# Decoder block with a hierarchical mixture of experts: down weights loaded and used by blocks of 512 output columns instead of by 128 rows

## The edit

The down piece of step 8+q now holds, for all 512 rows of an expert's `w_down`, the 512 output columns of block q. Its bytes are the same (1 MiB), but on each partition it is four runs of 512 float32 (2 KB) in place of one run of 2048 (8 KB). TensorE completes bank q in step 8+q, over four k inside the step, and `take_output` waits for that step's pieces in place of the semaphore `y_bank`, which goes away. For the last quad, scatter, adds and stores go block by block: `last_down` scatters block q-1 behind the matmuls of block q, into banks q and q+4 for the two halves of the tokens; `take_last` adds in that order; and the output is stored in four parts of 512 columns for all 256 tokens in place of two parts of 128 tokens with all columns.

```diff
--- before.py
+++ after.py
@@ -250,7 +250,7 @@
         piece_used, e_tanh, e_gate, e_act, e_tr, e_trout = map(
             sem, ("piece_used", "e_tanh", "e_gate", "e_act", "e_tr", "e_trout"))
 
-        y_bank, y_out, sc_bank, sc_out, x2_ok = map(sem, ("y_bank", "y_out", "sc_bank", "sc_out", "x2_ok"))
+        y_out, sc_bank, sc_out, x2_ok = map(sem, ("y_out", "sc_bank", "sc_out", "x2_ok"))
 
         dve_own, pool_own = map(sem, ("dve_own", "pool_own"))
 
@@ -431,7 +431,9 @@
                                  (gate_v if s < 4 else up_v)[:, ex, s % 4, :, :].rearrange("p a j f -> p (a j) f")
                                  ).then_inc(piece_landed[s % ROWS][e], 16)
                 else:
-                    sp.dma_start(slot, down_v[:, ex, s - 8, :].rearrange("p a d -> p (a d)")
+                    o = (s - 8) * 512
+                    sp.dma_start(slot.rearrange("p (k d) -> p k d", k=4),
+                                 down_v[:, ex, :, o:o + 512].rearrange("p a k d -> p (a k) d")
                                  ).then_inc(piece_landed[s % ROWS][e], 16)
 
             def load_quad(m, quad, first=False):
@@ -463,11 +465,11 @@
 
                 sp.wait_ge(sc_out, CREDIT + 8 * NQ * NPASS)
                 sp.nop()
-            for t in range(NT):
-
-                sp.wait_ge(sc_out, CREDIT + 8 * NQ - 4 * (NT - 1 - t))
-                sp.dma_start(out_v[:, t, :], x2[:, t, :]).then_inc(stored, 16)
-            sp.wait_ge(stored, 16 * NT)
+            for q in range(4):
+
+                sp.wait_ge(sc_out, CREDIT + 8 * NQ - 2 * (3 - q))
+                sp.dma_start(out_v[:, :, q * 512:(q + 1) * 512], x2[:, :, q * 512:(q + 1) * 512]).then_inc(stored, 16)
+            sp.wait_ge(stored, 16 * 4)
 
 
         @block.gpsimd
@@ -888,24 +890,26 @@
                     mm = nc.tensor.transpose(bank[7][:, f * P:(f + 1) * P], act_o[:, f * P:(f + 1) * P], ident[:, :])
                 mm.then_inc(e_tr, 1)
 
+            def down_block(m, q):
+
+                s = 8 + q
+                for k in range(4):
+                    for e in range(QE):
+                        if k == 0:
+                            wait_piece(m, s, e)
+                        o = k * P + e * CAP
+                        mm = nc.tensor.matmul(bank[q][e * CAP:(e + 1) * CAP, :], actT[:, o:o + CAP],
+                                              piece_slot[s % ROWS][:, e, k * 512:(k + 1) * 512],
+                                              start=(k == 0), stop=(k == 3))
+                        if k == 3:
+                            mm.then_inc(piece_used, 1)
+
             def down(m):
 
                 pe.wait_ge(e_trout, m + 1)
                 pe.wait_ge(sc_out, CREDIT + m * 8)
-                for k in range(4):
-                    s = 8 + k
-                    for q in range(4):
-                        for e in range(QE):
-                            if q == 0:
-                                wait_piece(m, s, e)
-                            o = k * P + e * CAP
-                            mm = nc.tensor.matmul(bank[q][e * CAP:(e + 1) * CAP, :], actT[:, o:o + CAP],
-                                                  piece_slot[s % ROWS][:, e, q * 512:(q + 1) * 512],
-                                                  start=(k == 0), stop=(k == 3))
-                            if q == 3:
-                                mm.then_inc(piece_used, 1)
-                        if k == 3 and q < 3:
-                            mm.then_inc(y_bank, 1)
+                for q in range(4):
+                    down_block(m, q)
 
             def scatter(m, n, i):
 
@@ -919,6 +923,25 @@
                         o = (NT * i + t) * P
                         nc.tensor.matmul(bank[q][:, :], hotT[:, o:o + P], y_sb[:, q * 512:(q + 1) * 512],
                                          start=True, stop=True).then_inc(sc_bank, 1)
+
+            def scatter_block(m, q):
+
+                pe.wait_ge(y_out, m * 4 + (q + 1))
+                for t in range(NT):
+                    o = (NT + t) * P
+                    nc.tensor.matmul(bank[q + 4 * t][:, :], hotT[:, o:o + P], y_sb[:, q * 512:(q + 1) * 512],
+                                     start=True, stop=True).then_inc(sc_bank, 1)
+
+            def last_down(m):
+
+                pe.wait_ge(e_trout, m + 1)
+                pe.wait_ge(sc_out, CREDIT + m * 8)
+                pe.wait_ge(e_act, m + 1)
+                for q in range(4):
+                    down_block(m, q)
+                    if q:
+                        scatter_block(m, q - 1)
+                scatter_block(m, 3)
 
             def group(n, following):
 
@@ -935,12 +958,13 @@
                     gather_rows(m + 2, n + 1, 0)
                     pe.wait_ge(g_raw, m * 4 + 12)
                 act_transposed(m + 1)
-                down(m + 1)
                 if following:
+                    down(m + 1)
                     gate(m + 2, 0)
-                scatter(m + 1, n, 1)
-                if following:
+                    scatter(m + 1, n, 1)
                     hot_transposed(n + 1)
+                else:
+                    last_down(m + 1)
 
             def moe_pass(ps):
                 gather_rows(ps * NQ, ps * NG, 0, isinstance(ps, int))
@@ -1726,15 +1750,16 @@
                 ve.wait_ge(g_hotT, n + 1)
                 v_.tensor_copy(hotT, bank[6][:, :]).then_inc(g_hotT_out, 1)
 
+            def take_block(m, q):
+
+                ve.wait_ge(piece_used, m * PIECES + (8 + q + 1) * QE)
+                cs = slice(q * 512, (q + 1) * 512)
+                v_.tensor_tensor(y_sb[:, cs], bank[q][:, :], gt2[:, cs], ALU.mult).then_inc(y_out, 1)
+
             def take_output(m):
 
                 for q in range(4):
-                    if q < 3:
-                        ve.wait_ge(y_bank, m * 3 + (q + 1))
-                    else:
-                        ve.wait_ge(piece_used, m * PIECES + PIECES)
-                    cs = slice(q * 512, (q + 1) * 512)
-                    v_.tensor_tensor(y_sb[:, cs], bank[q][:, :], gt2[:, cs], ALU.mult).then_inc(y_out, 1)
+                    take_block(m, q)
 
             def take_scatter(m):
 
@@ -1744,6 +1769,18 @@
                         ve.wait_ge(sc_bank, m * 8 + (4 * t + q + 1))
                         a = x2[:, t, q * 512:(q + 1) * 512]
                         v_.tensor_tensor(a, a, bank[q][:, :], ALU.add).then_inc(sc_out, 1)
+
+            def take_last(m):
+
+                ve.wait_ge(sc_out, CREDIT + m * 8)
+                take_block(m, 0)
+                for q in range(4):
+                    if q < 3:
+                        take_block(m, q + 1)
+                    for t in range(NT):
+                        ve.wait_ge(sc_bank, m * 8 + (2 * q + t + 1))
+                        a = x2[:, t, q * 512:(q + 1) * 512]
+                        v_.tensor_tensor(a, a, bank[q + 4 * t][:, :], ALU.add).then_inc(sc_out, 1)
 
             def take_rows(m):
 
@@ -1764,12 +1801,13 @@
                 up_half(m + 1)
                 if following:
                     take_rows(m + 2)
-                take_output(m + 1)
                 if following:
+                    take_output(m + 1)
                     gate_half(m + 2)
-                take_scatter(m + 1)
-                if following:
+                    take_scatter(m + 1)
                     take_hotT(n + 1)
+                else:
+                    take_last(m + 1)
 
             def moe_pass(ps):
                 one_hots(ps * NG, 0)
```

## The program it belongs to

```python
def hier_moe(h, w_group, b_group, w_expert, b_expert, w_gate_up, w_up, w_down):
    ...  # comb: weight of each token for each expert, non-zero for the chosen two
    out = jnp.zeros_like(hf)
    for g in range(N_GROUPS):
        a = jnp.einsum('nd,edf->nef', hf, w_gate_up[g])
        u = jnp.einsum('nd,edf->nef', hf, w_up[g])
        act = jax.nn.silu(a) * u * comb[:, g, :, None]
        out = out + jnp.einsum('nef,efd->nd', act, w_down[g])
    return out.reshape(B, S, D)

# in the block:  x = x + gt2 * hier_moe(h, ...)
```

## The kernel as it stood

| what | value |
|---|---|
| time, median of 3 runs | 1740.37 us (1739.27 to 1742.18) |
| the profiled execution's own time | 1732.99 us |
| its span in the trace | 1731.2 us |
| mean granted TensorE clock | 0.914 of full speed |
| TensorE matmul busy | 1358.5 us, 78% of the span |
| VectorE busy | 728.4 us, 42% |
| ScalarE busy | 376.8 us, 22% |
| bytes read from HBM | 606.08 MB |
| loads of gate, up and down weights | 128 each, 1024.0 KB each |
| issue to landing of a down load, median | 20.3 us |
| issue to landing of an output store (1024.0 KB), median | 4.7 us |

### One profiled run, no edit

The page is one execution under the profiler, slowest core; times in us unless marked ns, Lnnn a source line. Parts: engine busy times, 40 slices in busy tenths (PEclk is TensorE's granted clock), DMA queues, the critical chain, the costliest instruction groups (busy, mean ns, idle before and its releaser), DMA issues.

```text
span 1731.2 us, 18858 instructions
## 1 busy us (share of the span) xinstructions
PE 1358.5 (78%) x6888; PEld 771.1 (45%) x6888; DVE 728.4 (42%) x970; ACT 376.8 (22%) x666; POOL 41.7 (2%) x72
## 2 busy tenths in 40 slices
PE   1159999999999998987767767768777677778776
PEld 1158887899998876862212212212122112122111
DVE  7887788988876987851001001101010010011101
ACT  3034554355554333421100100100001001001000
POOL 3000000300000000000000000000000000000000
PEclk9569999999999999989899988988888899898998
DMA  9978889556666886977999999999999999999996
GB/s 370 401 261 316 272 296 323 189 182 207 218 226 246 303 306 236 331 318 316 424 425 425 424 425 423 423 425 425 425 423 425 421 426 424 426 424 426 425 424 274
DMA packets 114454, 609.25 MB, mean 352 GB/s; under 512 B 17350, under 2 KB 17350, under 8 KB 60358
## 3 DMA queue, kind: packets, MB, share of 16 engines
q1 hardware_dynamic: 106920, 603.66, 87.9%
q10 hardware_dynamic: 7460, 4.56, 0.9%
HBM read 606.08 MB, written 2.10 MB: 351 GB/s over the span
## 4 chain that ended last, share of the span: by engine, by line
PE 47%; DMA 38%; DVE 8%; issue 3%; ACT 3%; SPq 2%; DVEq 0%; POOL 0%; ACTq 0%
DMA arena<-in_w_gate_up 17%; DMA arena<-in_w_up 10%; PE bank L575 8%; PE bank L871 7%; PE bank L577 7%; PE bank L576 7%; DMA arena<-in_w_ada 5%; PE bank L902 4%; DMA arena<-in_w_down 4%; DVE arena L1262 4%; PE bank L823 3%; PE bank L920 3%; SPq L430 1%; PE bank L716 1%; PE bank L560 1%
## 5 line engine op out<-in xcount | busy, mean ns | idle before, releaser
L871 PE MATMUL bank<-arena 128*32 128x512 f32 x2048 | 393.5, 706 | 174.3 <-DMA arena<-in_w_gate_up 95.6
L575 PE MATMUL bank<-w_hi,hT_hi 128*128 128x512 f32 (+2 forms) x832 | 316.9, 381 | 14.0 <-DVE w_lo L1250 11.1
L576 PE MATMUL bank<-w_hi,hT_lo 128*128 128x512 f32 (+2 forms) x832 | 308.9, 371 | 0.0
L577 PE MATMUL bank<-w_lo,hT_hi 128*128 128x512 f32 (+2 forms) x832 | 308.6, 371 | 0.0
L871 PEld LDWEIGHTS bank<-arena 128*32 128x32 f32 x2048 | 87.1, 125 | 471.9 <-DMA arena<-in_w_gate_up 172.9
L975 ACT ACTIVATE w_hi<-arena 128x1024 fp32r<-128x1024 f32 (+1 forms) x208 | 207.1, 1005 | 275.6 <-PE bank L577 247.9
L1250 DVE TENSOR_TENSOR w_lo<-arena,w_hi 128x1024 fp32r<-128x1024 f32 (+1 forms) x208 | 239.8, 1155 | 64.1 <-ACT w_hi L975 62.9
L1262 DVE SCALAR_TENSOR_TENSOR arena<-arena,cond 128x1024 f32<-128x1024 f32 (+2 forms) x160 | 239.0, 1494 | 38.6 <-DMA arena<-in_w_ada 32.1
L902 PE MATMUL bank<-arena 128*32 128x512 f32 x1024 | 174.4, 698 | 56.2 <-DMA arena<-in_w_down 49.6
L575 PEld LDWEIGHTS bank<-w_hi,hT_hi 128*128 128x128 f32 x832 | 157.5, 189 | 42.2 <-issue 10.7
L576 PEld LDWEIGHTS bank<-w_hi,hT_lo 128*128 128x128 f32 x832 | 158.1, 190 | 19.5 <-issue 0.2
(11 more groups left out here) (179 smaller groups left out, 726.7 us busy)
## 6 DMA issues: line engine op xcount, KB each, us to landing
arena<-in_w_gate_up SPq DMA_DIRECT2D x128, 1024.0 KB, 20.1
arena<-in_w_up SPq DMA_DIRECT2D x128, 1024.0 KB, 21.1
arena<-in_w_down SPq DMA_DIRECT2D x128, 1024.0 KB, 20.3
arena<-in_w_ada SPq DMA_DIRECT2D x128, 512.0 KB, 4.5
arena<-in_w_ada SPq DMA_DIRECT2D x32, 1024.0 KB, 7.9
arena<-in_w_in SPq DMA_DIRECT2D x32, 948.0 KB, 6.7
arena<-in_w_in SPq DMA_DIRECT2D x32, 768.0 KB, 6.0
arena<-in_w_out SPq DMA_DIRECT2D x16, 1024.0 KB, 6.8
```

The costliest lines, as they stand in the source:

```text
L575: nc.tensor.matmul(out, hi, w_hi[:, s, cols_], start=start, stop=False)
L576: nc.tensor.matmul(out, lo, w_hi[:, s, cols_], start=False, stop=False)
L577: return nc.tensor.matmul(out, hi, w_lo[:, s, cols_], start=False, stop=stop)
L871: mm = nc.tensor.matmul(bank[b][e * CAP:(e + 1) * CAP, :], hG[:, 4 * c_ + j, o:o + CAP], piece_slot[s % ROWS][:, e, j * FE:(j + 1) * FE], ...
```

## A guess before measuring

DMA was taken to bound the MoE. Down loads in 2 KB runs would lose 12 us and the tail save 4.5 us, so 7.5 us slower, 1748 us; range 1736 (only the tail counts) to 1773 us.

## Measured

New time over old: 1.0117, so slower.

The changed kernel takes 1758.66 us (median of 4, 1758.06 to 1762.65) against 1739.82 us for the kernel before: ratio 1.0117, 95% interval 1.0102 to 1.0132, that is 18 to 23 us slower. The forecast was 1748 us, 8 us slower.

What follows compares the result with a forecast made beforehand.

Steps and rivals of the forecast that it cites:

- That DMA bounds the MoE: In the MoE between 1000 and 1200 us, queue packets fill 101.0% of the 16 engines at 424 GB/s.
- finishing banks earlier gives nothing ahead of the last quad: Inside a quad, TensorE and VectorE wait for weights, so completing banks sooner gains nothing before the last one.
- The tail: Behind the last landing: half the scatter saves 3.5 us, a smaller last store 1 us, together about 4.5 us.
- about 4 us: Down matmuls of the last block, behind the last landing, take the same time after the change as the 4.10 us before.
- the price of cutting an 8 KB run: Down loads, 134 MB in 2 KB runs: 4 ns per further run, 12 ns in 309, 12 us lost.
- twice the share of small packets: Reason that the short window of 4 KB runs may overstate its up to 12 ns per run.
- the upper end of the range: Down loads paying the full 12 ns per run, 37 us in all, giving 1773 us.

## Afterwards

### Why the direction was right and the size wrong

**The main cause: the length of the runs.** The forecast was 7.5 us slower; the changed kernel is 18.8 us slower by the medians (18 to 23 us by the interval), because its down loads are cut into runs of 2 KB where they had been runs of 8 KB. Where DMA bounds the MoE, a quad (the loads of four experts, 48 MiB) takes 122.09 us in place of 118.55. A kernel that kept the whole rows, the old order of work and the old tail, and only wrote each row in four runs of 2 KB, took 122.07 us for a quad and 1762.41 us in all, against 1738.02 us for the kernel before: the whole loss from this one thing. With block loads in the last quad alone, the other seven by rows, the quads took 118.55 us and the kernel 1738.14 us: without the short runs in the other quads the loss is gone.

**What is ruled out.** In the changed kernel the four runs of a partition lie 128 rows of 8 KB apart, 1 MiB, and each is a quarter of its row. The kernel that kept the whole rows reads 8 KB in one piece and loses the same, so the places in HBM are not needed for the loss. The Trainium skill (DMA: Bandwidth & Descriptors, section Latency and other measured facts) tells of copies between HBM tensors that moved at 207 GB/s where the partitions' rows lay 512 KiB apart and at 103 where they lay 4 MiB apart. In this kernel the rows of neighbouring partitions lie 8 KB apart in both layouts and only the four runs of one partition 1 MiB, and no such fall is to be seen: the lower rate was 387 GB/s in both. A queue without work is ruled out as well: the engines were 105% busy in the slow stretches, and a down load took 13.8 us from issue to landing where one lands every 2.6 us, so some five were under way at any time.

**That DMA bounds the MoE, and that finishing banks earlier gives nothing ahead of the last quad: right.** The engines are 101 to 102% busy between 1000 and 1200 us before and after, and all that the quads show is the change of the rate. TensorE went from 146 to 141 us of matmuls in these 200 us, which is the slower supply.

**The tail: right in what it is worth, but the trace of the changed kernel doesn't show all of it.** The prediction saw half of the scatter (3.5 us) and part of the last store (1 us, an estimate) taken off the end, 4.5 us. The scatter fell from 7.08 to 3.65 us and the time behind the last add from 5.3 to 3.6 us. Two further kernels had their last down matmuls with TensorE's granted clock at full speed: the changed kernel with the old tail put back took 16.7 us from the last landing to the end, and a kernel with block loads and the new tail for the last quad alone took 11.8 us, 4.9 us less. Between the two profiled executions of before and after it was only 17.2 to 14.4 us, 2.8 us less: the last 26 down matmuls ran at a granted clock of 0.56 (1747 to 1753 us), so mostly at the lower of its two levels, and took 6.48 us, against 4.10 us at 0.87 before and 3.62 us at 1.00 in those two kernels. The prediction took "about 4 us" for them in both kernels. These durations differ from one execution to the next by nearly as much as the tail gained.

**The step that failed: the price of cutting an 8 KB run.** The prediction took 4 ns for each further run, 12 ns in the 309 ns that an engine needs for 8 KB, 12 us in all. In the steady quads the cuts cost 3.53 us. A quad's down weights are 16 MiB, 128 rows of 8 KB on each of the 16 engines, so this is 27.6 ns for each 8 KB, or 9.2 ns for each further run, over twice the 4. From the first gate load to the last landing it came to 24.2 us where 12 were forecast; less than eight times 3.53 (28.3), as the first and the last quad together lost only 3.0. Put right in this one term, the prediction's sum is 24.2 - 4.5 = 19.7 us, inside the measured 18 to 23.

**Why 4 ns was taken.** The trace of before held loads in 4 KB runs, at 408 GB/s with the engines full, which gives 12 ns for one cut of an 8 KB run. The prediction set this aside as too high, because the short window held "twice the share of small packets". That is a misreading. In the window of the 4 KB runs 32 of 430 packets were under 512 B, 7.4%; in that of the 8 KB runs it was 1290 of 11640, 11.1%. For each MB it was 20 against 15, not twice. So the rows gave no ground for a cut from 12 ns to a third, and the 4 ns had no measurement behind it. Taken as they stood, the 12 ns were too high the other way: three cuts would have cost 36 ns, or 37 us in all, the upper end of the range. The measured 24.2 us lie half way between the two.

**Whether each cut costs the same.** A kernel with down pieces of 256 rows by 1024 columns, so with runs of 4 KB and one cut in 8 KB, bears on this. In three steady quads it lost 1.12 us each against the kernel before, 8.7 ns for each 8 KB. In the same three quads the changed kernel, with three cuts, lost 3.33 us each, 26.0 ns. Within some 0.3 us a quad, by which the kernel before differs between its own first and last three quads, that is the same cost for each cut. But its next three quads lost 2.89 us each, with stretches of 18 us at 378 GB/s (1352 to 1370 us) and 365 GB/s (1592 to 1610 us), and as a whole it was 16 us slower than the kernel before (1754.14 us) where a third of the loss had been expected. So a fixed cost for each run is borne out by its first quads alone. What slowed the later ones isn't shown.

**A rule beside it.** The Trainium skill (DMA: Bandwidth & Descriptors, section Why small descriptors are slow (HBM only)) counts some 3 further cycles for each packet beside one for every 32 bytes. An estimate by that page, without the 32 bytes of descriptor metadata for each operation that it names as a second cost, is 4 x (64 + 3) = 268 cycles for four runs of 2 KB and 256 + 3 = 259 for one of 8 KB, 3.5% more. The direction agrees with this case; the measured 27.6 ns in 309 are 8.9%, and the measurement decides.

**What stays open.** Where inside the DMA path the time goes wasn't separated: the reading of HBM, the writing of SBUF and the handling of the descriptors all have the short runs in common. Nor does any run show why the down phases have two levels of rate, or why with runs of 4 KB the later quads were slower still (365 GB/s from 1592 to 1610 us, 170 GB/s over the last 12 us of loads against 307 before).

### What to carry to other kernels

Where loads bound a stage, a layout that shortens the contiguous run pays on every byte of the stage, while the order of work that it allows may pay once, at the end: price both from the trace, and try the short runs only in the round that gains (here even that gave nothing clear of noise, 1738.14 against 1738.02 us). If the trace has loads of another run length with the engines full, take their rate as the first estimate, and lower it only for a reason that the rows bear out: count the small packets before blaming them. A short window can err by a third, here 12 ns for a cut against about 9. An average over rounds is looked at round by round before it is called the cost of anything, as half of the rounds with 4 KB runs lost 1.1 us and the other half 2.9. A gain of a few us at the end is read with the granted clock beside it, as the same 26 matmuls took 3.62 to 6.48 us here.

### What the runs showed of the hardware

- Runs of 8 KB moved at 424 to 425 GB/s, of 4 KB at 411 to 421, of 2 KB at 387 to 409, all with the 16 engines over 100% busy. In the down phases looked at, each length below 8 KB has two levels: the phase begins at the lower one, runs at the higher for some 12 to 18 us in its middle, and ends at the lower.
- With 4 KB runs the later down phases ended far lower, at 365 GB/s from 1592 to 1610 us with the engines 96% busy, and the last 12 us of loads moved at 170 GB/s, against 307 with 8 KB runs. A rate measured in the middle of a phase would have missed this.
- Short runs also hold the issuing engine: an issue of a down load took 0.33 us (median) in 8 KB runs, 2.09 us in 4 KB and 2.31 us in 2 KB runs, the last nearly the 2.6 us in which a load moves. It held nothing up here: some five loads were under way at any time and the engines stayed full. The shortest issue of a load in 2 KB runs took 0.37 us, so the rest is taken to be waiting and not work, which no run shows by itself.
